# First loads, transposes and splits of a stage moved to the end of the stage before it: mixer, folding and attention of a decoder layer

## What was changed

- Opening: each of the 4 first x tiles has a buffer of its own (`xin` and parts of `v`) and its own PSUM pair; gain and the first two weight units are issued from ACT's queue; w_s goes into `xres`; the turn of w_s and gain rows stands behind unit 1 and their copies behind split 3. In units 0 to 3 the tile is now the outer loop, and in unit 0 PE waits per tile.
- Last mixer step: g_mem and the 2 memory tiles are loaded, normalised, turned and split as the next x tiles are in other steps, into `memory.hi` and `memory.lo`; two further units (20, 21) are the first w_k of head 0 in two halves; w_v of head 0 is loaded raw. SP doesn't wait for the landing of the last store of x1; DVE waits for it in folding.
- Folding: starts with the k product of head 0, which stands outside the loop now; B is drained in two halves; in the last head the first tile of x1 is loaded, turned between the two halves of B and split.
- Attention: tile 0's load, turn and split are gone; score 0 goes into the banks of `mixed`; the turn of tile 1 stands inside it (behind k = 4 of 8) and into pT_hi/pT_lo; score 1 follows directly, in step 0. A wait of DVE for the rank constants is two steps later.

```diff
         def unit_source(u):
+            if u >= UNITS:
+                rows = slice((u - UNITS) * D // 2, (u - UNITS + 1) * D // 2)
+                return ins["w_k"][0, rows, 0:XDIM].rearrange("(k p) n -> p k n", p=P)
...
+        def split_units(last):
+            return UNITS + MORE if last else UNITS
+        def coming(last):
+            return MT if last else ST
+        def turned_first(t):
+            return bank[:, 2 * t:2 * t + 2, :].rearrange("p b (k n) -> p (b k) n", n=P)
...
+            def load_memory(t):
+                sp.wait_ge(xT_ps, TILES + t + 1)
+                sp.dma_start(xin[:, t], ins["mem"][0, t * P:(t + 1) * P, :]).then_inc(x_in[t], 16)
...
-                for u in range(2, UNITS):
+                for u in range(2, split_units(last)):
                     load_unit(units, u)
                     if u == 10 and not last:
                         load_x(tiles_next, 0)
                         load_x(tiles_next, 1)
+                    if u == 10 and last:
+                        sp.wait_ge(x_scaled, 2 + TILES)
+                        sp.dma_start(gain[:], ins["g_mem"].broadcast_to((P, D))).then_inc(gain_in, 16)
+                        for t in range(MT):
+                            load_memory(t)
                     k = u - FIRST_WO - 2
                     if is_first(i) and 0 <= k < KD:
                         if k:
                             sp.wait_ge(wo_lo_done, k)
+                        else:
+                            sp.wait_ge(ws_turned, 1)
...
+                    if t == 0 and last:
+                        sp.wait_ge(unit_used, 2 + SUPERS * UNITS)
+                        sp.dma_start(memory.first_v[:].rearrange("p (k n) -> p k n", k=KD),
+                                     ins["w_v"][0, :, 0:XDIM].rearrange("(k p) n -> p k n", p=P)).then_inc(first_v_in, 16)
...
-                    wait_apart(sp, sp_passed, (x1_out, done))
-            load_x(0, 0)
-            load_x(0, 1)
-            sp.dma_start(gain[:], ins["g_mix"].broadcast_to((P, D))).then_inc(gain_in, 16)
-            load_x(0, 2)
-            load_x(0, 3)
-            sp.dma_start(v[:, 0:2, :].rearrange("p a (h s) -> p (a h) s", s=CHUNK),
+                    if not (last and t == ST - 1):
+                        wait_apart(sp, sp_passed, (x1_out, done))
+                if last:
+                    sp.wait_ge(first_v_in, 16)
+            for t in range(ST):
+                sp.dma_start(x_first[t], x[0, t * P:(t + 1) * P, :]).then_inc(x_first_in[t], 16)
+            sp.dma_start(xres[:].rearrange("p (h s) -> p h s", s=CHUNK),
                          ins["w_s"][0].rearrange("h t s -> t h s")).then_inc(ws_in, 16)
-            load_unit(0, 0)
-            load_unit(0, 1)
+            sp.sem_inc(x_in[0], 16 * ST // 2)
+            sp.sem_inc(x_in[1], 16 * ST // 2)
...
+            act.dma_start(gain[:], ins["g_mix"].broadcast_to((P, D))).then_inc(gain_in, 16)
+            for u in range(2):
+                act.dma_start(as_unit(w_raw, u), unit_source(u)).then_inc(raw_in[u], 16)
             for t in range(ST):
-                square_x(0, 0, t)
-                if t >= 1:
-                    turn_x(0, t - 1)
-            turn_x(0, 3)
+                act.wait_ge(x_first_in[t], 16)
+                act.wait_ge(x_sq, t + 1)
+                act.activation(square[:], x_first[t], ACT.Square, accum_out=ssx_first[:, t:t + 1]).then_inc(x_sq, 1)
             split_unit(0, 0, 0)
+            for t in range(ST):
+                act.wait_ge(xT_ps, t + 3)
+                act.activation(hT_hi[:, :, t * P:(t + 1) * P], turned_first(t), ACT.Copy).then_inc(hT_hi_done, 1)
             split_unit(0, 0, 1)
...
             dve.sem_inc(x_scaled, 2)
+            dve.wait_ge(gain_in, 16)
             for t in range(ST):
-                scale_x(0, t)
-                if t >= 1:
-                    turn_x(0, t - 1)
-            turn_x(0, 3)
-            dve.wait_ge(ws_turned, 1)
-            dve.tensor_copy(wsT[:], bank[:, 0:2].rearrange("p b (h n) -> p (b h) n", n=CHUNK)).then_inc(ws_copied, 1)
-            dve.wait_ge(gains_turned, 1)
-            dve.tensor_copy(keep.cols[:, 0:GAIN_ROWS], bank[:, 7, 0:GAIN_ROWS]).then_inc(gains_kept, 1)
+                dve.wait_ge(x_r, t + 3)
+                dve.scalar_tensor_tensor(x_first[t], x_first[t], rx_first[:, t:t + 1], gain[:],
+                                         ALU.mult, ALU.mult).then_inc(x_scaled, 1)
             split_unit(0, 0)
+            for t in range(ST):
+                dve.wait_ge(hT_hi_done, t + 2)
+                cols = slice(t * P, (t + 1) * P)
+                dve.tensor_tensor(hT_lo[:, :, cols], turned_first(t), f32(hT_hi[:, :, cols]), ALU.subtract).then_inc(hT_lo_done, 1)
             split_unit(0, 1)
...
+            def turn_constants():
+                pe.wait_ge(ws_in, 16)
+                for h in range(HEADS):
+                    mm = pe.transpose(bank[:, 4 + h // 4, (h % 4) * P:(h % 4 + 1) * P], xres[:, h * CHUNK:(h + 1) * CHUNK],
+                                      keep.ident[:])
+                mm.then_inc(ws_turned, 1)
+                pe.wait_ge(rows_in, 16 * len(COLS))
+                pe.transpose(bank[:, 7, 0:GAIN_ROWS], rows[:], keep.ident[0:GAIN_ROWS, 0:GAIN_ROWS]).then_inc(gains_turned, 1)
...
-                        for kk in range(2):
-                            for t in range(ST):
+                        for t in range(ST):
+                            if is_first(i) and u == 0:
+                                pe.wait_ge(hT_hi_done, t + 2)
+                                pe.wait_ge(hT_lo_done, t + 2)
+                            for kk in range(2):
                                 k, cols = 2 * u + kk, slice(t * P, (t + 1) * P)
                                 mm = product(pe, bank[:, t], hT_hi[:, k, cols], hT_lo[:, k, cols],
                                              hi[:, kk], lo[:, kk], k == 0, k == KD - 1)
                         mm.then_inc(unit_used, 1)
+                        if is_first(i) and u == 1:
+                            turn_constants()
...
+            sp.wait_ge(v_ps, XHEADS)
+            sp.wait_ge(memory.x1_out, 16 * TILES)
+            sp.dma_start(memory.xa[:], x1[0:P, :]).then_inc(tile_in, 16)
...
-                act.wait_ge(b_ps, n1)
-                act.activation(fold.b_hi[:, bass.ds(h * MT, MT), :].rearrange("p m n -> p (m n)"),
-                               bank[:, 0:4].rearrange("p b n -> p (b n)"), ACT.Copy).then_inc(b_hi, 1)
+                for t in range(MT):
+                    act.wait_ge(b_ps, snap(act, h * MT + t + 2))
+                    act.activation(fold.b_hi[:, bass.ds(h * MT + t, 1), :].rearrange("p m n -> p (m n)"),
+                                   bank[:, 2 * t:2 * t + 2].rearrange("p b n -> p (b n)"), ACT.Copy).then_inc(b_hi, 1)
+                    if last and t == 0:
+                        act.wait_ge(tile_ps, 1)
+                        act.activation(memory.xT_hi[:], bank[:, 4:6].rearrange("p b n -> p (b n)"), ACT.Copy).then_inc(tile_hi, 1)
...
-            dve.wait_ge(mem_r, 1)
-            dve.wait_ge(gain_mem_in, 16)
-            for t in range(MT):
-                dve.scalar_tensor_tensor(mem_raw[:, t], mem_raw[:, t], rm[:, t:t + 1], gain[:],
-                                         ALU.mult, ALU.mult).then_inc(mem_scaled, 1)
-            dve.wait_ge(k_hi, 1)
-            dve.tensor_tensor(w_lo[:, 0], raw[:, 0], f32(w_hi[:, 0]), ALU.subtract).then_inc(k_lo, 1)
-            dve.wait_ge(mem_hi, 1)
-            dve.tensor_tensor(memT_lo[:], bank[:, 0:4].rearrange("p b (k n) -> p (b k) n", n=MEM), f32(memT_hi[:]),
-                              ALU.subtract).then_inc(mem_lo, 1)
+            dve.sem_inc(k_lo, 1)
+            dve.wait_ge(memory.x1_out, 16 * TILES)
...
+                    mm.then_inc(b_ps, 1)
+                    if last and t == 0:
+                        pe.wait_ge(tile_in, 16)
+                        pe.wait_ge(a_lo, 4 * XHEADS + 4)
+                        for k in range(KD):
+                            mm = pe.transpose(bank[:, 4 + k // 4, (k % 4) * P:(k % 4 + 1) * P],
+                                              memory.xa[:, k * P:(k + 1) * P], keep.ident[:])
+                        mm.then_inc(tile_ps, 1)
...
+        TURN_BEHIND = 4
+        def is_first(i):
+            return isinstance(i, int) and i == 0
+        def scores_of(j):
+            return mixed if is_first(j) else scored
+        def turned_of(j):
+            return (pT_hi[:], pT_lo[:]) if isinstance(j, int) and j == 1 else (xT_hi, xT_lo)
...
-            sp.dma_start(xa[:], x1[0:P, :]).then_inc(xa_in, 16)
+            sp.sem_inc(xa_in, 16)
             sp.dma_start(gain3[:], ins["g_ffn"].broadcast_to((P, D))).then_inc(gain3_in, 16)
...
+                if is_first(i):
+                    turn1(1)
                 if has(i, 0):
                     exps(i)
-                if has(i, 1):
+                if has(i, 1) and not is_first(i):
```

(63 more changed lines are left out.)

189 lines of the change are left out of this document (97 added, 92 removed).

## The computation

```python
# mixer
x = x + hybrid_mixer(rmsnorm(x, g_mix), w_in, conv_w, g_v, w_s, b_s, ...)  # @ w_out inside
# cross-attention with 256 memory tokens, 4 heads of 256 columns
mem_n = rmsnorm(mem, g_mem)
q = rmsnorm(x, g_xattn) @ w_q;  k = mem_n @ w_k;  v = mem_n @ w_v
p = softmax(q @ k.T * 256 ** -0.5);  x = x + (p @ v) @ w_o
# top-1 group, top-2 experts of 32, then a final rmsnorm
x = x + hierarchical_moe(rmsnorm(x, g_ffn), ...)
```

## Baseline

| | us |
|---|---|
| median of 3 runs (2141.38 to 2142.55) | 2142.53 |
| the profiled execution | 2141.41 |
| its span, first to last instruction | 2139.7 |
| PE busy | 1950.3 |
| DVE busy | 1211.7 |
| ACT busy | 952.4 |

### One profiled run, no edit

How to read it: one execution, slowest core, us unless ns; L and a number is a source line. 1 busy time by engine, 2 the same in 40 slices (tenths; PEclk the granted TensorE clock), 3 DMA queues, 4 the chain that set the end, 5 groups by cost and what they waited for, 6 DMA issues and landing times. The chain is left out here.

```text
span 2139.7 us, 33353 instructions
## 1 busy us (share of the span) xinstructions
PE 1950.3 (91%) x9745; PEld 1625.5 (76%) x9746; DVE 1211.7 (57%) x1582; ACT 952.4 (45%) x1284; POOL 388.6 (18%) x487
## 2 busy tenths in 40 slices
PE   5999999999997896999999945999999999999960
PEld 4788888888876895888888834888888888888850
DVE  3643543543532562344444445779968687887753
ACT  2431331231320452323223314668867676776653
POOL 1230220220210001011111120123213132231212
PEclk9999999999999898999999967999999999999985
DMA  3523323323322542222222227899999899998938
GB/s 123 178 78 136 111 69 128 119 69 118 99 70 96 179 138 86 79 79 79 79 79 79 79 94 259 307 346 371 372 344 351 293 350 346 331 378 297 315 79 329
DMA packets 183497, 401.81 MB, mean 188 GB/s; under 512 B 15690, under 2 KB 95090, under 8 KB 183428
## 3 DMA queue, kind: packets, MB, share of 16 engines
q1 hardware_dynamic: 168196, 349.91, 45.3%
q0 software_dynamic: 12928, 42.59, 7.8%
q10 hardware_dynamic: 2304, 8.39, 1.0%
HBM read 344.45 MB, written 56.39 MB: 187 GB/s over the span
## 5 line engine op out<-in xcount | busy, mean ns | idle before, releaser
L2099 DVE TENSOR_TENSOR moe_w_lo<-moe_raw,moe_w_hi 128x1024 fp32r<-128x1024 f32 x408 | 472.8, 1218 | 52.2 <-ACT moe_w_hi L2006 48.8
L2006 ACT ACTIVATE moe_w_hi<-moe_raw 128x1024 fp32r<-128x1024 f32 x408 | 404.9, 1052 | 66.0 <-PE moe_ps L1900 47.4
L369 ACT ACTIVATE w_hi<-w_raw 128x1024 fp32r<-128x1024 f32 x80 | 84.7, 1060 | 312.3 <-PE mix_ps L111 227.3
L109 PE MATMUL moe_ps<-moe_w_hi,moe_xT_hi_A 128*128 128x512 f32 x544 | 217.1, 399 | 1.7 <-DVE moe_xT_both_B L2131 1.5
L111 PE MATMUL moe_ps<-moe_w_hi,moe_xT_lo_A 128*128 128x512 f32 x544 | 213.6, 393 | 0.0
L110 PE MATMUL moe_ps<-moe_w_lo,moe_xT_hi_A 128*128 128x512 f32 x544 | 213.2, 392 | 0.0
L468 DVE TENSOR_TENSOR w_lo<-w_raw,w_hi 128x1024 fp32r<-128x1024 f32 x80 | 99.4, 1244 | 185.5 <-ACT w_hi L369 185.3
L109 PE MATMUL mix_ps<-hT_hi,w_hi 128*128 128x512 f32 x512 | 200.6, 392 | 1.0 <-issue 1.0
L110 PE MATMUL mix_ps<-hT_lo,w_hi 128*128 128x512 f32 x512 | 199.3, 389 | 0.0
L111 PE MATMUL mix_ps<-hT_hi,w_lo 128*128 128x512 f32 x512 | 199.2, 389 | 0.0
L109 PEld LDWEIGHTS moe_ps<-moe_w_hi,moe_xT_hi_A 128*128 128x128 f32 x544 | 103.2, 190 | 23.3 <-issue 2.1
(11 more groups left out here) (324 smaller groups left out, 4129.7 us busy)
## 6 DMA issues: line engine op xcount, KB each, us to landing
moe_raw<-in_w_gate_dram SPq DMA_DIRECT2D x136, 512.0 KB, 7.6
moe_raw<-in_w_up_dram SPq DMA_DIRECT2D x136, 512.0 KB, 8.9
moe_raw<-in_w_down_dram SPq DMA_DIRECT2D x136, 512.0 KB, 6.7
w_raw<-in_w_in_dram SPq DMA_DIRECT2D x80, 512.0 KB, 3.9
xin<-in_x_dram SPq DMA_DIRECT2D x16, 512.0 KB, 4.1
xres<-in_x_dram SPq DMA_DIRECT2D x16, 512.0 KB, 3.4
x<-xres SPq DMA_DIRECT2D x16, 512.0 KB, 2.7
xa<-x SPq DMA_DIRECT2D x16, 512.0 KB, 3.9
```

The lines of the kernel that those rows point to most:

```text
L109: pe.matmul(out, ahi, bhi, start=first, stop=False)
L369: act.activation(out, w_raw[:, u % 2], ACT.Copy).then_inc(hi_done, 1)
L2006: act.activation(w_hi[:, u], raw[:, b], ACT.Copy).then_inc(hi_done, 1)
L2099: dve.tensor_tensor(w_lo[:, u], raw[:, b], f32(w_hi[:, u]), ALU.subtract).then_inc(lo_done, 1)
```

## Expected

PE, busy 91% of the span, was taken as the bound, with holes where stages begin. Gains of 11.8 + 18.3 + 5.0 = 35.1 us off the 2142.5 median gave 2107, range 2103 to 2111 (2098 to 2114 with rivals).

## Timing with the edit

The edit saved 1.7% of the run time.

The changed kernel takes 2105.82 us (median of 4 runs, 2105.67 to 2106.73) against 2141.95 us for the kernel before on the same chip (4 runs, 2140.9 to 2142.55). The ratio is 0.9834, with a 95% interval of 0.9818 to 0.9849. That is 36.1 us less where 35.1 were forecast. The profiled execution has a span of 2105.0 us against 2139.7, so 34.7 us less. I read the two traces in the order of the prediction.

The account below looks back on a forecast made before the run.

Parts of the forecast that it names:

- Opening (A): Start of the mixer: first product at 18.5 instead of 31.54, less 1.2 us of transposes moved onto PE; gain 11.8 us.
- The landing of x3: Opening: the last x tile's load lands between 10.6 and 14.4 us, middle 12.5 taken; first product 6.0 us later.
- Mixer to folding (B): Mixer's end to folding's first product: folding starts PE at 689.4 against 707.68; gain 18.3 us, bounds 17 to 20.
- The split ahead of y: Last mixer step: split 21 stands ahead of gelu, y high and y low, delaying the output product by 1.05 us.
- The memory's second turn: Last mixer step: the second memory transpose stands in full PE and costs 1.0 us.
- The stage's start: Mixer to folding: last store takes 0.3 us to issue, then 0.9 us until folding begins, without waiting for a landing.
- Folding to attention (C): Folding's end to attention's first output product: that product starts at 850.3 against 855.26; gain 5.0 us, bounds 3 and 13.
- C's bound of 13: Folding to attention: upper bound of the gain, 13 us, if the turn of tile 1 causes no stall.
- score 0 doesn't stall: Attention's first step: the turn of tile 1 does not stall score 0, 8 us more gain, 2099; chance 0.08.
- the second rival: Transfers at their slow ends (x3, w_q, SP's list, last mixer step): 6.4 us less gain, 2113; chance 0.13.
- Slower by code fetch: PE waits for instructions, 10.41 us at each of four straight-line places: 41.6 us lost, 2149; chance 0.03.
- The fourth: Semaphore counts still make stages wait for x1's store and split weights; only the opening is left, 2130; chance 0.03.

Follow-up runs that it names:

- the kernel without the tile: Changed kernel without its last part: folding doesn't turn the first attention tile, attention as in the kernel before; 2111.75 us, ratio 0.9854.
- repeat: The changed kernel run again with nothing changed, beside the kernel before; 2107.47 us against 2142.29, ratio 0.9839.
- the opening alone: Kernel before with only the opening's part of the diff (x tile buffers, loads on ACT's queue, constants behind unit 1); 2131.23 us against 2143.95, ratio 0.9944.
- one queue: Changed kernel with all the opening's loads issued by SP and none by ACT; 2107.51 us, ratio 0.9830.
- turn behind 42: Changed kernel with the attention's second tile turned behind 42 of score 0's 48 products instead of 30; 2102.98 us, ratio 0.9814.
- split behind y: Changed kernel with the split of unit 21 moved behind the last group's y chain in the mixer's last step; 2106.96 us, ratio 0.9837.

## Afterwards

### Why the prediction was right, and where its sizes were off

**Opening (A), 11.8 us forecast.** The landing of x3 (11.86 for 12.5) and the first product (17.78 for 18.5) are right within 0.7 us, and from the one to the other it is 5.92 us for 6.0. Most of the 0.7 is a misread slice: by the earlier trace rows 0.93 MB had moved by 5.0 us and 1.34 by 6.0, not 0.93 by 6.0. Put right, the sum gives a landing between 9.6 and 13.4 and a middle of 11.5. The middle itself held: by the changed kernel's own slices 3.4 MB had moved at 11.4, halfway between the 2.6 and the 4.2. One step failed: the sum left the clock of the first products as it was in the kernel before. PE's transposes of the four tiles now come close behind each other and the last ones are hot (1.09 us), and the product begins behind 1.27 us of standing still, not 3.89. Nine products at 0.23 us and not 0.43 bring 1.8 us. The edit doesn't bring them each time, as the half clocked start of the kernel without the tile shows. So the part was undersized: by the first product and the hot start, less the 1.2 us of moved transposes, it is 13.76 + 1.8 - 1.2 = 14.4 us. By the start of the last s products of the mixer it was 13.1 us in the changed kernel, 14.2 in its repeat and 14.6 alone. The difference lies in the first mixer step, where PE of the changed kernel stops twice, for 1.3 us together:

```profile
82.32 0.47 PE L109 MATMUL mix_ps<-hT_hi,w_hi 128*128 128x512 f32 x1 [0.63 <-issue]
89.74 0.47 PE L109 MATMUL mix_ps<-hT_hi,w_hi 128*128 128x512 f32 x1 [0.68 <-issue]
```

The repeat shows only the second stop, of 0.57 us, and the kernel before neither. DVE's low half of the unit (L530) ends 0.1 us ahead of each, at 82.22 and 89.64, behind pieces of w_out for whose loads ACT waited, 4.91 and 2.18 us. What causes the stops is not shown: the opening alone has the second one too (0.41 us), but one queue, turn behind 42 and split behind y have the same x tiles' opening and neither.

**Mixer to folding (B), 18.3 us forecast.** The split ahead of y cost 3.12 - 2.04 = 1.08 us for 1.05, and moving it away gave 1.07 back. The memory's second turn cost 47.80 - 46.93 = 0.87 for 1.0. The stage's start was mis-sized: from the last store to w_q it is 1.93 us, where 0.3 + 0.9 were taken; the step read at the folding's end is shorter than the one here, and what fills the other 0.7 us stays open. PE so stands still for 3.51 us ahead of the folding, not 2.7. From the store to the first product it is 21.72 - 2.16 = 19.56 us less, so the part gives 19.56 - 1.08 - 0.87 = 17.6 us. The half clocked start held: granted clock 0.50 from 677 to 680. The bounds, 17 to 20, took in 17.6; the 19.3 by the ratios have B's halving in them, which is worth 1.9.

**Folding to attention (C), 5.0 us forecast.** All its steps are in the trace: the folding's end later, the transposes of tile 1 behind 30 score products, the hole of 6.98 us for 7, the restart at half clock, and the exposed low half of prob. The measured gain is 4.31 us. Of the 0.7 us that are missing, 0.2 lie in the folding, which is 105.90 - 105.27 = 0.63 us longer for 0.45. The other 0.5 lie in the attention, and there in the restart: the hole ends 15.84 us behind the attention's start (829.2 - 813.4 = 15.8 forecast), and from there to prob's transposes it is 18.12 us where 846.8 - 829.2 = 17.6 were forecast.

**Sum.** In the changed kernel's profiled execution the parts are 13.1 + 17.6 + 4.3 = 35.0 us, which is 855.26 - 820.22. The sum of 35.1 came out this close by luck: A brought 1.3 us more than forecast, and B and C 0.7 us less each. The inner range, 2103 to 2111, doesn't follow from the bounds of the parts: added as if independent they give 3.0 us upwards, and downwards 2.5 without C's bound of 13 and 8.4 with it. Behind the attention the routing begins at 1240.04 us and not at 1274.28, 34.2 us earlier.

**Rivals.** That score 0 doesn't stall (2099) is not what the change does, but it is what one moved load makes of it: 2099.43 us. None of the four slow ends of the second rival showed: x3 landed at 11.86 and not at 14.4, PE waits for no load in the folding, SP's list let the tile's load land when forecast, and in the last mixer step only the forecast 1.08 and 0.87 us were lost. The brief stops in the first mixer step were in no rival. Slower by code fetch: no wait of PE for its queue stands at any of the new straight-line places; the one where routing begins is there as before, 10.34 to 12.58 us in these kernels. The fourth is excluded, as all three parts are in the trace.

### What to carry to other kernels

Before work is moved across the border of two stages, write down what the next operation of the new order waits for, and follow that transfer back to its place in the issuing queue: here one load behind constants that were not needed yet cost 9 us, a quarter of what the whole change gained, and issuing it earlier took three lines and a condition. Size the remains of a hole in two terms, the standing still and the half clocked restart behind it, as taking away the first takes away the second. Read small edits from the distance between two neighbouring marks of the trace, since the time of the whole doesn't resolve them, and count the half clocked products between the marks: in these traces they moved such a distance by 1.0 to 1.6 us with no edit there.

### What the runs showed of the hardware that was not expected

- The half clocked spell at the start of the folding varies although the hole ahead of it doesn't. With PE idle for 3.51 us ahead of it, the spell was 15 products long in the repeat and 28 in the kernel with the split behind y. That is 13 x 0.09 = 1.2 us, enough to cancel that edit. Over all eleven traces it was 15 to 28 products. What sets it stays open.
- After an idle time of 4.39 us as after 6.98 the attention's transposes took 1.97 us and not 1.03. 1.27 us of idle time ahead of the mixer's first product left it hot in the changed kernel; in the kernel without the tile the same opening and the same 1.27 us were followed by nine half clocked products, with a granted clock of 0.50 from 19 to 21, which cost it 1.6 us by the first mixer step.
